# A gated linear recurrence computed level by level: shared key and query buffer, half-width scores, a split exponent product, and the output gate's projection moved behind the core

## The diff under test

Keys and queries of a level share one buffer, since at each level a token is either a key or a query: one exponential buffer of 8 slots for all 256 tokens of a head is multiplied in place by a strided view that takes keys for lower halves and queries for upper halves. All this mixing is on VectorE (eight operations for a head), and GpSimd no longer works in the core. The scores of the masked levels are made for the 64 upper-half queries alone, so a unit's scores fill one bank of 512 columns instead of two; six small additions (with a wait after each) replace the reduction over levels. The log forget gates are split into high and low parts, and the exponents are two products of rounded parts accumulated in a bank instead of one product in full float32. The f projection comes out by feature, so the bounds are per-partition scalars, the key needs no transposition, and the logarithm is transposed instead. The low parts of weight tiles in this mixer are made by VectorE instead of GpSimd. The four g tiles are multiplied behind the core, between the steps of the output normalization. The pieces of the bound are computed earlier, in the mixer before.

```diff
-    put("levels", np.concatenate(lev[:4] + [before] + lev[4:] + [upto], 1))
-    put("lmask", np.concatenate(msk + [np.eye(P)], 1))
+    put("levels", np.concatenate(lev + [before] + lev[4:] + [upto], 1))
+    put("lmask", np.concatenate([m[:, (p >> l & 1) > 0] for l, m in enumerate(msk[:MASKED])] + [np.eye(P)], 1))
...
+        area(2 * DC * S)
+        kq = area(DC, 2, S)
+        keyT, qT = kq[:, :, 0, :], kq[:, :, 1, :]
         v = area(TT, D)
+        dec = area(2, 8, S)
+        late = area.same(2 * 8 * S)(12 * P)
+        sm = area(2, TT, 512)
...
+        scx = area(2, S)
+        lmask = area(512)
+        gT = area(DC, S)
...
+        def halves(a, l):
+
+            return a.rearrange("p (b a i) -> p b a i", a=2, i=1 << l)
+
+        def sources(hh, l):
+
+            k = kq[:, hh, 0, :]
+            m = 1 << l
+            return bass.AP(tensor=k.tensor, offset=k.offset,
+                           ap=[list(k.ap[0]), [2 * m, S // (2 * m)], [S + m, 2], [1, m]])
...
-                t_o = T["hgrn_out"]
-                for t in range(t_f + 2, t_o + 1):
-                    low(pool, nc.gpsimd, t)
...
-                        pool.wait_ge(scored, w - 1)
-                    nc.gpsimd.tensor_tensor(kd[:, w % 3], decay[:, w % 2],
-                                            bcast(keyT[:, hh, tt * P:(tt + 1) * P], 1, 8), ALU.mult)\
-                        .then_inc(k_dec, 1)
...
+                pool.wait_ge(late_in, 32)
+                nc.gpsimd.tensor_copy(levels[:, :], late).then_inc(levels_in, 1)
...
                 for i in range(1, 4):
-                    by_token(pe, t_f + i, hsp, between=lambda q, i=i: (i, q) == (1, 1) and nrm_hgrn.spread(pe))
+                    by_feature(pe, t_f + i, hsp, between=lambda q, i=i: (i, q) == (1, 1) and nrm_hgrn.spread(pe))
                 for i in range(4):
                     by_feature(pe, t_q3 + i, hsp)
-                pe.wait_ge(forget, 3)
+                pe.wait_ge(logged, 1)
                 pe.wait_ge(x_normed, DC)
-                for c in range(DC):
...
+                for i in range(4):
+                    tt, half = i // 2, i % 2
+                    for c in range(4):
+                        mm = nc.tensor.transpose(B[2 + i][:, c * P:(c + 1) * P],
+                                                 fT[:, 4 * half + c, tt * P:(tt + 1) * P], ident)
+                    mm.then_inc(lf_turned, 1)
                 for i in range(4):
                     by_token(pe, t_i + i, hsp)
-                for i in range(4):
-                    by_feature(pe, t_g + i, hsp)
...
+                pe.wait_ge(lf_split, 4)
+                pe.wait_ge(levels_in, 1)
...
                 def exponents(w):
                     hh, tt = w // 2, w % 2
                     if w >= 2:
...
                     for b in range(2):
-                        c0 = b * (512 + P * tt)
-                        mm = nc.tensor.matmul(B[2 * (w % 2) + b][:, :], lf[:, tt, hh * P:(hh + 1) * P],
-                                              late[:, c0:c0 + 512], start=True, stop=True)
+                        c0 = 512 * (1 + tt) if b else 0
+                        o = B[2 * tt + b][:, :]
+                        nc.tensor.matmul(o, lf_hi[:, tt, hh * P:(hh + 1) * P], levels[:, c0:c0 + 512], start=True,
+                                         stop=False)
+                        mm = nc.tensor.matmul(o, lf_lo[:, tt, hh * P:(hh + 1) * P], levels[:, c0:c0 + 512],
+                                              start=False, stop=True)
                     mm.then_inc(summed, 1)
 
                 def scores(w):
                     hh, tt = w // 2, w % 2
...
-                    mm = nc.tensor.matmul(B[5][:, 3 * P:4 * P], keyT[:, hh, tk], qT[:, hh, tk], start=True, stop=True)
+                    pe.wait_ge(mixed, hh + 1)
+                    if w >= 2:
+                        pe.wait_ge(masked, w - 1)
+                    d = dec[:, hh % 2]
+                    for l in range(MASKED):
+                        nc.tensor.matmul(B[4 + tt][:, l * HD:(l + 1) * HD].rearrange("p (b i) -> p b i", i=1 << l),
+                                         d[:, l, tk], halves(d[:, l, tk], l)[:, :, 1, :], start=True, stop=True)
+                    nc.tensor.matmul(B[4 + tt][:, MASKED * HD:], keyT[:, hh, tk], qT[:, hh, tk], start=True, stop=True)
+                    if hh and not tt:
+                        pe.wait_ge(cross_in, hh)
+                    mm = nc.tensor.matmul(B[6][:, P + tt * HD:P + (tt + 1) * HD], d[:, 6, tk],
+                                          d[:, 6, tt * P + HD:(tt + 1) * P], start=True, stop=True)
                     if tt:
-                        if hh:
-                            pe.wait_ge(cross_in, hh)
-                        mm = nc.tensor.matmul(B[6][:, 0:P], kd[:, (w - 1) % 3, 4, :], qd[:, w % 3, 7, :],
-                                              start=True, stop=True)
+                        mm = nc.tensor.matmul(B[6][:, 0:P], d[:, 7, 0:P], d[:, 7, P:S], start=True, stop=True)
                     mm.then_inc(scored, 1)
 
                 def outputs(hh):
...
-                    for k in range(4 * i, 4 * i + 4):
-                        mm = nc.tensor.matmul(B[2][:, k:k + 1], sq8[:, k * P:(k + 1) * P], ones[:, 0:1],
-                                              start=True, stop=True)
-                    mm.then_inc(sq_ps, 1)
+                    cols = slice(hh * P, (hh + 1) * P)
+                    c = scx[:, hh % 2, :]
+                    for tt in range(TT):
+                        nc.tensor.matmul(B[7][:, tt * P:(tt + 1) * P], v[:, tt, cols], sm[:, hh % 2, tt, MASKED * HD:],
+                                         start=True, stop=False, skip_group_check=True)
+                        nc.tensor.matmul(B[7][:, tt * P + HD:(tt + 1) * P], v[0:HD, tt, cols],
+                                         c[0:HD, P + tt * HD:P + (tt + 1) * HD], start=False, stop=tt == 0,
+                                         skip_group_check=True)
+                    nc.tensor.matmul(B[7][:, P:S], v[:, 0, cols], c[:, 0:P], start=False, stop=True,
+                                     skip_group_check=True).then_inc(o_ps, 1)
+
+                for k in range(HG_H + 2):
+                    if k < HG_H:
+                        exponents(2 * k)
+                        exponents(2 * k + 1)
+                    if 1 <= k <= HG_H:
+                        scores(2 * k - 2)
+                        scores(2 * k - 1)
+                    if k >= 2:
+                        outputs(k - 2)
+
+                by_feature(pe, t_g, hsp)
+                pe.wait_ge(sq_in, HG_H)
+                for k in range(NU):
+                    mm = nc.tensor.matmul(B[2][:, k:k + 1], sq8[:, k // 2, k % 2 * P:(k % 2 + 1) * P], ones[:, 0:1],
+                                          start=True, stop=True)
+                mm.then_inc(sq_ps, 1)
+                by_feature(pe, t_g + 1, hsp)
                 pe.wait_ge(o_inv, 1)
                 for i in range(4):
                     spread(B[3 + i], [roots[:, k:k + 1] for k in range(4 * i, 4 * i + 4)]).then_inc(o_spread, 1)
+                by_feature(pe, t_g + 2, hsp)
+                by_feature(pe, t_g + 3, hsp)
                 out3_pe(pe)
...
+                act.wait_ge(clamped, 4)
+                nc.scalar.activation(fT, fT, ACT.Ln).then_inc(logged, 1)
...
+                    act.wait_ge(lf_turned, i + 1)
+                    half = slice(i % 2 * 512, (i % 2 + 1) * 512)
+                    nc.scalar.activation(lf_hi[:, i // 2, half], B[2 + i][:, :], ACT.Copy).then_inc(lf_high, 1)
...
+                def exps(w):
+                    hh, tt = w // 2, w % 2
+                    act.wait_ge(summed, w + 1)
+                    if hh >= 2:
+                        act.wait_ge(scored, 2 * hh - 2)
+                    for b in range(2):
+                        i = nc.scalar.activation(dec[:, hh % 2, 4 * b:4 * b + 4, tt * P:(tt + 1) * P],
+                                                 B[2 * tt + b][:, :].rearrange("p (l t) -> p l t", l=4), ACT.Exp)
+                    i.then_inc(decayed, 1)
...
+                        nc.scalar.activation(scx[:, hh % 2, :], B[6][:, 0:S], ACT.Copy).then_inc(cross_in, 1)
+                    if 2 <= k < HG_H + 2:
+                        hh = k - 2
                         act.wait_ge(o_ps, hh + 1)
                         nc.scalar.activation(oh[:, hh, :], B[7][:, 0:S], ACT.Copy).then_inc(o_in, 1)
...
+                        act.wait_ge(o_in, hh + 1)
+                        nc.scalar.activation(sq8[:, hh, :], oh[:, hh, :], ACT.Square).then_inc(sq_in, 1)
...
+                def forget_gate(i):
+                    part = fT[:, 2 * i:2 * i + 2, :]
+                    dve.wait_ge(f_sigmoid, i + 1)
+                    for c in (2 * i, 2 * i + 1):
+                        a = nc.vector.tensor_scalar(fT[:, c, :], fT[:, c, :], lower_rest[:, c:c + 1], lower[:, c:c + 1],
```

(188 more changed lines are left out.)

161 lines of the change are left out of this document (42 added, 119 removed).

## The computation

```python
q, f, i, g = jnp.split(h @ w_in, 4, axis=-1)          # w_in: 1024 x 4096
forget = lb + (1.0 - lb) * jax.nn.sigmoid(f)          # lb: one bound per feature
key_in = 1.0 - forget
log_f = jnp.log(forget)
# S_t = diag(exp(log_f_t)) S_{t-1} + k_t v_t^T ; o_t = S_t^T q_t
o = _chunk_gated_recurrence(heads(silu(q)), heads(key_in), heads(i), heads(log_f))
o = _rmsnorm(o, out_norm) * silu(heads(g))
y = o.reshape(B, S, D_MODEL) @ w_out
```

## Where the time went without the edit

| quantity | value |
|---|---|
| median of 3 runs | 1177.84 us (1175.24 to 1178.67) |
| the profiled execution, its span | 1179.69 us, 1177.1 us |
| busy over the span | PE 92%, PEld 85%, DVE 68%, ACT 46%, POOL 17% |
| granted TensorE clock, mean | 0.968 |
| core of the third mixer (first exponents to last values' product) | about 499 to 589 us of the span |
| behind the core, to the last stall of the output projection | about 589 to 610 us |

### One profiled run, no edit

The page is one execution under the profiler, slowest core; times in us unless marked ns, Lnnn a source line. Parts: engine busy times, 40 slices in busy tenths (PEclk is TensorE's granted clock), DMA queues, the critical chain, the costliest instruction groups (busy, mean ns, idle before and its releaser), DMA issues. The chain is left out here.

```text
span 1177.1 us, 20526 instructions
## 1 busy us (share of the span) xinstructions
PE 1086.7 (92%) x8274; PEld 1002.3 (85%) x8274; DVE 801.1 (68%) x1177; ACT 541.3 (46%) x858; POOL 195.7 (17%) x98
## 2 busy tenths in 40 slices
PE   7999999998998879978689899999799899999997
PEld 6999899986778879956579899999788798999996
DVE  5655767677765592089935777778667647777785
ACT  5444544554655535422223545445564444553541
POOL 4000022000002586655332000000200330000000
PEclk9899999999998889999969999999899999999998
DMA  7444346942123464500023566566332143656650
GB/s 250 145 143 143 108 146 191 258 137 72 37 67 113 128 179 146 176 1 1 1 73 107 144 194 189 153 198 193 104 107 72 37 143 109 184 172 182 187 165 36
DMA packets 176952, 152.80 MB, mean 130 GB/s; under 512 B 6838, under 2 KB 169205, under 8 KB 176757
## 3 DMA queue, kind: packets, MB, share of 16 engines
q1 hardware_dynamic: 176690, 151.81, 42.6%
q10 hardware_dynamic: 194, 0.05, 0.0%
HBM read 148.71 MB, written 1.05 MB: 127 GB/s over the span
## 5 line engine op out<-in xcount | busy, mean ns | idle before, releaser
L416 PE MATMUL bank<-h_high,w_high 128*128 128x256 f32 x1248 | 365.1, 293 | 16.6 <-DVE work L2238 6.0
L417 PE MATMUL bank<-h_low,w_high 128*128 128x256 f32 x1248 | 356.0, 285 | 0.0
L418 PE MATMUL bank<-h_high,w_low 128*128 128x256 f32 x1248 | 355.9, 285 | 0.0
L380 ACT ACTIVATE w_high<-ring 128x2048 fp32r<-128x2048 f32 x138 | 262.8, 1906 | 112.6 <-PE bank L418 102.8
L416 PEld LDWEIGHTS bank<-h_high,w_high 128*128 128x128 f32 x1248 | 242.2, 194 | 27.0 <-issue 16.4
L390 DVE TENSOR_TENSOR w_low<-ring,w_high 128x2048 fp32r<-128x2048 f32 x104 | 239.3, 2302 | 12.8 <-ACT w_high L380 11.2
L417 PEld LDWEIGHTS bank<-h_low,w_high 128*128 128x128 f32 x1248 | 242.4, 194 | 0.7 <-issue 0.5
L418 PEld LDWEIGHTS bank<-h_high,w_low 128*128 128x128 f32 x1248 | 242.2, 194 | 0.0
L1021 ACT ACTIVATE ffn_conv<-ffn_normed,par 128x256 f32<-128x256 f32 x88 | 48.1, 594 | 198.2 <-DVE ffn_normed L1034 198.2
L563 POOL TENSOR_TENSOR h<-h 128x512 f32<-128x512 f32 x18 | 43.7, 2426 | 559.1 <-ACT h L547 558.5
L1043 DVE SCALAR_TENSOR_TENSOR ffn_conv<-ffn_normed,par,ffn_conv 128x254 f32<-128x254 f32 (+1 forms) x176 | 77.3, 481 | 65.6 <-ACT ffn_conv L1021 60.5
(11 more groups left out here) (342 smaller groups left out, 2020.8 us busy)
## 6 DMA issues: line engine op xcount, KB each, us to landing
ring<-in_ffn_w_up_dram SPq DMA_DIRECT2D x44, 1024.0 KB, 6.0
ring<-in_ffn_w_down_dram SPq DMA_DIRECT2D x22, 1024.0 KB, 5.0
ring<-in_fox_w_in_dram SPq DMA_DIRECT2D x16, 1024.0 KB, 5.8
ring<-in_hgrn_w_in_dram SPq DMA_DIRECT2D x16, 1024.0 KB, 5.7
ring<-in_nsa_w_in_dram SPq DMA_DIRECT2D x14, 1024.0 KB, 5.4
ring<-in_fox_w_out_dram SPq DMA_DIRECT2D x4, 1024.0 KB, 5.1
ring<-in_nsa_w_out_dram SPq DMA_DIRECT2D x4, 1024.0 KB, 5.2
ring<-in_hgrn_w_out_dram SPq DMA_DIRECT2D x4, 1024.0 KB, 5.2
```

The costliest lines, as they stand in the source:

```text
L380: i = nc.scalar.activation(dst, src, ACT.Copy)
L416: nc.tensor.matmul(o, ah, bh, start=start, stop=False, **kw)
L417: nc.tensor.matmul(o, ah, bl, start=False, stop=False, **kw)
L418: return nc.tensor.matmul(o, al, bh, start=False, stop=stop, **kw)
```

## On the chip

Change in run time: -3.6%.

| quantity | before | after |
|---|---|---|
| median | 1176.58 us (4 runs) | 1135.2 us (1129.17 to 1136.28, 4 runs) |
| ratio after / before | | 0.9636, 95% interval 0.9597 to 0.9675 |
| the profiled execution's span | 1177.1 us | 1134.5 us |
| busy share PE, DVE, ACT, POOL | 92, 68, 46, 17% | 94, 68, 48, 7% |
| ahead of the core | 106.2 us | 70.8 us (93.6 with the 22.8 us of the four g tiles) |

The kernel is 41 us faster; 1144 us (1127 to 1162) was forecast. The three stretches are bounded by TensorE's products in the trace: the last sum of squares ahead of this mixer, the first exponents, the last values' product, and the first sum of squares of the next norm. The g tiles are 192 products that follow each other every 0.119 us, 22.8 us in all. Put where they were, the gains are 12.6, 24.5 and 4.8 us, 41.9 of the 42.6 us between the two spans. The forecast had 4, 22 and 8.

The account below looks back on a forecast made before the run. VectorE was taken to pace the core before and TensorE after; gains of 22 us in the core, 8 behind and 4 ahead sum to about 34 us, giving 1144 us, with 1127 to 1162 holding 8 times in 10.

Parts of the forecast that it names:

- The core: In the core, a head falls from 10.7 to 7.3 us, paced by TensorE; with ramps about 68 us against 90, gaining 22.
- two prices of TensorE: In the core, a score pass stays about 0.12 us at half the columns; split exponents of 512 columns take about 0.22.
- GpSimd's part in the core: In the core, VectorE mixes a head's 2048 columns without GpSimd in about 3 us, from 1.22 us per 1024 columns.
- Ahead of the core: Before the core, VectorE's slow gate chain, which held up TensorE once by 6 us, shrinks: 4 us gained.
- Behind the core: After the core, the moved g tiles fill about 20 us up to the last stall; 8 us expected back.

## Looking back

### Why the prediction was right, and where it was wrong

**The main cause.** The kernel is 41 us faster mainly because VectorE no longer sets TensorE's pace in this mixer. In the core VectorE's work for a head fell from about 10.7 to 6.05 us, so the core went from 91.0 to 66.5 us, with TensorE now the pacer at 7.45 us a head. Ahead of the core, 12.6 us came back, mainly because the arithmetic of the forget gate's lower bound no longer fills VectorE's queue. With that arithmetic alone left out of the kernel before, the stretch ahead of the core fell from 106.2 to 91.9 us and the kernel took 1165.02 us, against 1178.92 us beside it.

**The core: right.** The prediction put a head at 7.3 us with TensorE as the pacer and VectorE at 6.4, and the gain at 22 us. Measured are 7.45, 6.05 and 24.5 us. Its two prices of TensorE held: a score pass over 64 columns takes the 0.12 us of one over 128, so half-width scores save TensorE nothing (they halve what VectorE masks), and split exponents of 512 columns follow each other every 0.23 us (0.22 was said, though the 0.119 us of 256 columns, twice, is 0.24). That TensorE paces the new core was tested: with the exponents in full float32 put back a head took 9.01 us instead of 7.45, and the core 74.4 us instead of 66.5. So the split is about a third of the core's gain; the other 16.6 us came without it. By the rows of the two traces VectorE saved 4.6 us a head: 1.3 on scaling keys and queries, 1.3 on the masks and 2.0 on adding up the levels; no run undid these one at a time. That the split counts only since VectorE's work shrank is argued and not shown: before, TensorE waited 20 us in the core for the other two engines, and the split was not tried there.

**GpSimd's part in the core: right.** The prediction priced VectorE's mixing at the rate it has alone. With the key scaling moved from GpSimd to VectorE in the kernel before, the time did not move (ratio 1.0004, 0.9982 to 1.0026): 2.07 us an operation became 1.22, and there were twice as many. The help had been paid back by waiting. The timeline of the kernel before shows one such wait:

```profile
519.88 2.35 POOL L2072 TENSOR_TENSOR work<-work 128x1024 f32<-128x1024 f32 x1 [3.02 <-ACT work L2205]
521.06 2.26 DVE L2282 TENSOR_TENSOR work<-work 128x1024 f32<-128x1024 f32 x1
```

GpSimd's operation ends at 522.23 us, and VectorE's, which started beside it, ends 1.09 us later, about the time it takes alone. The Trainium skill, page "SBUF — State Buffer", section "Who interferes with whom", says that a VectorE instruction with two inputs in SBUF contends with a GpSimd instruction that reads SBUF, the later one being held until the earlier ends, and that the reduction never does. The traces agree: 2.07 us beside GpSimd against 1.22 without it for the first kind, 1.94 against 1.93 us for the reduction.

**Ahead of the core: the mechanism was seen, the size missed.** The prediction took 4 us for this term, from one wait of 6.0 us. The stretch gave 12.6 us. The step that failed was to read the one longest wait instead of the stretch: its window shows 10.4 us of idle TensorE and a granted clock of 0.94, worth by estimate another 6.4 us; of the two, 2.6 and 1.4 us were left after the change. The windows around that wait in the kernel before show how the two go together:

```profile
430.00:440.00 10.00, 5.25 (x24) 5.28 (x25) 10.00 (x5) 3.06 (x3) 4.71 (x2) 0.66 0.54 169
440.00:450.00 10.00, 10.00 (x86) 10.00 (x86) 5.78 (x5) 3.53 (x3) 6.32 (x2) 1.00 0.35 105
```

TensorE does 24 products in ten microseconds and then 86: VectorE is busy for all of the first ten, and the clock is 0.66 in them. The second part missed was the start: VectorE waited 10.05 us for the load of the bound's rows ahead of the norm's roots, and TensorE 2.2 us for those; without the bound that wait of TensorE is gone. Nor was GpSimd the main reason here, as a first reading of 5.5 us operations beside it suggests. With the low parts moved from GpSimd to VectorE the stretch shrank by 2.4 us where the bound was kept, and by 0.8 us where it was left out too, little more than two traces differ by; leaving out the bound was worth 14.3 us, and 12.7 with the low parts on VectorE. The reciprocal of 1024 numbers takes 6.5 us with GpSimd or without it. By feature the same reciprocal is on 8 numbers a partition (before, and then after):

```profile
404.71 6.55 DVE L2246 RECIPROCAL work<-work 128x1024 f32<-128x1024 f32 x1 [0.32 <-ACT work L2180]
392.19 0.20 DVE L2278 RECIPROCAL lower_rest<-lower_exp 128x8 f32<-128x8 f32 x1 [5.56 <-PEq L1640]
```

The reciprocal and the three operations behind it on VectorE took 22.7 us before and 0.7 us after. Only the subtraction and the exponential of the bound moved into the mixer before; these four still stand here, ahead of the norm's roots. No run changed the layout or the order alone, so how the gain divides between them is not shown.

**Behind the core: too much expected.** The prediction took 8 us from the g tiles that fill the chain of the normalization. The stretch gave 4.8 us, and with the g tiles put back ahead of the core it lost only 1.3 of them, by one trace of each; 3.5 us come from the shorter chain, and which of its pieces brings them was not tried apart. The tiles do fill the chain, but partly at the low clock. The windows of after, from the first g tile to the spreading of the roots:

```profile
529.30:536.20 6.90, 6.90 (x49) 6.90 (x48) 0.00 (x1) 2.29 (x4) 0.00 (x0) 0.78 0.48 154
536.20:540.50 4.30, 4.30 (x36) 4.30 (x35) 2.69 (x2) 1.91 (x1) 0.00 (x0) 0.85 0.00 0
540.50:548.50 8.00, 8.00 (x47) 8.00 (x48) 0.55 (x2) 2.19 (x3) 0.00 (x0) 0.65 0.42 131
```

TensorE is never idle in these 19.2 us, yet the missing clock is worth by estimate 1.5 + 0.6 + 2.8 = 4.9 us. One wait of 2.6 us for the last gate's low part follows.

**The sum.** 34 us were forecast and about 42 came, by the two traces. The terms missed by 8.6 us too little ahead of the core, 2.5 too little in it and 3.2 too much behind it. That the last miss took back part of the first was luck.

### What to carry to other kernels

When the engine that feeds TensorE is relieved, price the stretch by TensorE's idle time and its granted clock in a window, not by the longest single wait: here the idle time and the clock that came back were worth three times that term. Before giving a second engine half of an elementwise job, look at what the first one's operations cost beside it; here a factor of 1.7 on VectorE's own operations left the sharing worth nothing that could be seen in a core of 91 us. Values that are one per feature belong on partitions: the same arithmetic as rows of 1024, with their load and their use, cost 14 us of the path.

### What was not expected of the hardware

- In the kernel after, products with weights on 64 partitions stand between products with weights on 128. From 488.77 to 490.56 us (load to next load) five products of two passes each, two of them with weights on 64 partitions, take 0.18 us a pass, where passes of scores in a row take 0.12. The four products with a change behind them take 0.36 to 0.43 us each, the last, with none behind it, 0.22. The Trainium skill, page "TensorEngine Tiling (Array Packing)", section "Key Properties", says that a change of the tiling mode drains TensorE. The trace agrees in direction, by about 0.6 us a head; that these products change the mode is taken from their shapes, and no run here took the 64-partition products out.
- With more work on TensorE at the start of the core its clock stayed up. With exponents in full float32, TensorE was busy for 7.3 of the core's first 8 us, and the second 8 us ran at a granted clock of 1.00. In the kernel after it was busy for 5.6 of 7.6 us, and the next 8 us ran at 0.57; with the g tiles put back ahead of the core, for 4.8 of 7.8 us, and the next 8 at 0.60. The clock gave back about 3.4 of the 12.5 us that the longer exponents cost. That the work kept the clock up is read from these three traces; no run tried it alone.
